# The depthwise convolution of a two-layer hybrid backbone wholly on VectorE, with a transposed first norm and norms tile by tile

## The chip, the cores and the metric

The kernel runs on one core of a Trainium2 chip. The metric is the device time of one execution in microseconds (us); lower is better. The core has TensorE (PE, matrix products into the PSUM banks), VectorE (DVE), ScalarE (ACT, activations), GpSimd (POOL) and SyncE (SP, here only a queue that issues DMAs). Each engine works through its own instructions in order and waits on semaphores for the others.

## What is computed

Two trunk layers over 256 latent tokens and 256 context tokens of width 1024. Each layer normalises and modulates both streams, projects them, runs gated linear attention (4 heads, two directions), neighbourhood attention (6 heads) and a convolution module side by side, mixes them with `w_out`, and ends with a mixture of 16 experts, two for each token. The parts that matter here:

```
def rmsnorm(x, g):
    y = xf * lax.rsqrt(jnp.mean(xf * xf, axis=-1, keepdims=True) + EPS)
    return (y * g)

hx = rmsnorm(x, g_mix[l]) * (1 + mx[1]) + mx[0]     # mx = silu(c) @ w_mod[l] + b_mod[l], six parts of 1024

def conv_module(u, w_dw, b_dw, ln_g, ln_b):          # CONV_K = 31 taps, CONV_WIDTH = 256 channels
    a, gate = jnp.split(u, 2, axis=-1)
    hcv = a * jax.nn.sigmoid(gate)
    hcv = lax.conv_general_dilated(hcv, w_dw, ..., feature_group_count=CONV_WIDTH) + b_dw
    return jax.nn.silu(layernorm(hcv, ln_g, ln_b))

aff = jax.nn.sigmoid((h @ router_w).astype(jnp.float32))   # 16 experts, then a choice of two
```

## The kernel before

Tokens stand in four tiles of 128 (tiles 0 and 1 latent, 2 and 3 context; `NT` = 4, `NX` = 2). Layer 1 needs only the latent tiles after its projections (`tiles_out`). Every engine has one long program, written in its order by hand; `did(..., key)` raises a named semaphore and `past(key)` is what another engine waits for. PSUM banks 4 to 6 are a ring of three that PE takes with `take`; a bank is free again when `emptied` says that DVE or ACT has read it. Weights pass through `dring`, three slots of 1.5 MB; SP waits for the slot to be released before the next load.

**Start.** SP loads the constants, then units of `w_mod` (1 MB each, four for a part of 1024 columns). `mod_unit` (L1752) multiplies them; `mod_out` (L1271) adds bias and gain on DVE. The two early parts (`MOD_EARLY`: scale, then shift) are written by POOL to DRAM (`modd`, L737) and read back, broadcast to all partitions, into `rows` (`first_rows`, L781). `norm` on DVE and `norm_act` on ACT then do for tiles 0 and 1 and, after that, for tiles 2 and 3: a sum of squares (`sumsq`, L483), the deviation of both tiles at once (`deviation`, L489; `stats`, L1152), and `apply` (L1161): two operations of 1024 columns. PE transposes the result (`turn_rows`, L1768) into `hT`, ACT and DVE write it as a high and a low half (`hTh`, `hTl`), and only then the projections begin.

**Projections.** 27 sub-jobs a layer (`sub_job`, L1785). For each, ACT makes a high half and DVE a low half of a slice of weights (`sub_high`, `sub_low`), and PE multiplies three pairs of halves over 8 slabs of 128 rows. The order in layer 0 begins with q and k.

**Attention stage.** `na(steps)` on PE, DVE and ACT walks through the heads and tiles of neighbourhood attention (24 steps in layer 0, 12 in layer 1). In one step n PE transposes the exponentials (`pt`, L1868), multiplies the scores of step n+2 (`scores`, L1855 and L1856), multiplies one or two late modulation units (L1760), does its share of convolution taps (`conv_tap`, L1883), and multiplies with the values (`no`, L1879). DVE copies `pt` (L1409), takes the maximum of step n+2 (L1400), does its taps (`tap`, L1419) and scales the result (`na_out`, L1416). Between these steps stand four groups (direction, head pair) of gated linear attention: `differences`, `scaled`, the states and two masked score matrices on DVE; `kt`, `kv`, scores and outputs on PE (L1904 to L1947).

**Convolution.** Channels are two tiles (`ct`). For channel tile 1 DVE accumulates 31 taps into `ca4`. For channel tile 0 ACT builds for each tap a diagonal matrix of its weights (`diag`, L1023), and PE multiplies it with the shifted input of every token tile (L1888), into the unused columns of banks 0 to 3 (`conv_acc`). The taps are shared out over the steps before the tail; `tail` then lets ACT take the sums out (`cevac`, L1047), and DVE and PE do the layernorm.

**End of a layer.** After `w_out` (`project`, L1982) `norm(l, "ffn", ...)` adds the residual for each tile (L1238, L1240) and normalises again in pairs. `router` (L1993) multiplies each transposed tile of 128 tokens, as weights, with the 16 columns of `rw` over 8 slabs (L2001). ACT takes the Sigmoid (L1082), DVE makes the routing tables, and the expert loop begins. After layer 1's experts `norm(DEPTH, "fin", ...)` gives the output.

```
for ml, (part, u) in share(mod_units(l), n, len(lst)):
    mod_unit(ml, part, u)
for j in taps_at(l, n):
    conv_tap(j)
...
def conv_tap(j):
    pe.wait_ge(*past("diag", l, j))
    for t in tiles_out(l):
        mm = pe.matmul(conv_acc(t), diag(j), cp4[:, 0, t // NX, at:at + P], ...)
```

## Time and profile before

| | us |
|---|---|
| median of 3 runs | 2009.97 (2006.13 to 2018.46) |
| the profiled execution, its own time | 2009.45 |
| its span in the trace | 2007.6 |

The span runs from the first to the last instruction of the trace; 1.85 us of the execution lie around it. Busy time is time in which an engine ran an instruction. Of PE the table of stages also gives the granted clock, as a share of 2.4 GHz (1.0 is the upper of two levels, 0.5 the lower), and of DMA the mean busy share of its 16 engines. Matrix products of float32 appear as two records for an instruction. "x16" counts records.

### The profile page before, as it was taken

The numbers are of one execution on the slowest core, as the hardware profiler recorded it, in microseconds if no ns is written. First come the engines' busy times: TensorE is split into PE (matmuls) and PEld (weight loads), VectorE is DVE, ScalarE is ACT, GpSimd is POOL, SyncE is SP. The second block draws the span as 40 slices with busy tenths as digits, with TensorE's granted clock in tenths as the row PEclk, the third lists the DMA queues.
The fourth block names the chain that finished last, engine by engine and source line by source line (L and its number), as shares of the span: only waits on it lengthen the run. The fifth ranks groups of instructions, "written<-read, shape, count | busy, mean of one in ns | idle before, by whom it ended". The sixth has DMA issues, their size and how long they took to land.

```text
span 2007.6 us, 50439 instructions
## 1 busy us (share of the span) xinstructions
PE 1716.1 (85%) x21836; PEld 1100.7 (55%) x21836; DVE 491.9 (25%) x959; ACT 315.4 (16%) x664; POOL 173.4 (9%) x300
## 2 busy tenths in 40 slices
PE   3799999795999997899978399998599997787983
PEld 1578677444566663466545388664456654443541
DVE  0434566634000000000000645663400000000002
ACT  1232322210000000000000433421110000000001
POOL 4300010100000000000000430000000000000000
PEclk9799998895999999999999699988699999999997
DMA  8652244670168999999998495348159999999995
GB/s 286 178 158 74 84 148 140 220 292 30 59 232 308 369 403 412 408 400 401 407 408 306 137 232 146 134 147 340 70 199 399 382 408 413 407 413 407 405 406 210
DMA packets 122951, 551.05 MB, mean 274 GB/s; under 512 B 18498, under 2 KB 46436, under 8 KB 73732
## 3 DMA queue, kind: packets, MB, share of 16 engines
q1 hardware_dynamic: 91092, 487.85, 62.2%
q0 software_dynamic: 17424, 49.67, 8.9%
q10 hardware_dynamic: 14368, 12.59, 2.1%
q8 instruction: 48, 0.79, 0.2%
q14 instruction: 19, 0.16, 0.0%
HBM read 520.98 MB, written 29.07 MB: 274 GB/s over the span
## 4 chain that ended last, share of the span: by engine, by line
PE 63%; DMA 22%; DVE 8%; ACT 2%; SPq 2%; issue 2%; ACTq 0%; POOL 0%; DVEq 0%; POOLq 0%
PE ps L2067 22%; DMA arena<-in_w_gate 11%; PE ps L2082 10%; DMA arena<-in_w_down 8%; PE ps L1809 7%; PE ps L1988 4%; PE ps L1803 4%; PE ps L1888 2%; PE ps L1760 2%; DMA dring<-in_w_mod 2%; PE ps L1856 2%; PE ps L2047 2%; PE ps L1879 1%; PE ps L2055 1%; SPq L672 1%
## 5 line engine op out<-in xcount | busy, mean ns | idle before, releaser
L2067 PE MATMUL ps<-arena 128*32 128x256 f32 x11264 | 644.3, 384 | 68.4 <-DMA arena<-in_w_gate 39.1
L2067 PEld LDWEIGHTS ps<-arena 128*32 128x32 f32 x11264 | 357.3, 111 | 339.8 <-DMA arena<-in_w_gate 57.4
L2082 PE MATMUL ps<-arena 128*32 128x256 f32 x5632 | 328.4, 382 | 30.5 <-DMA arena<-in_w_down 24.3
L2082 PEld LDWEIGHTS ps<-arena 128*32 128x32 f32 x5632 | 178.2, 110 | 157.6 <-issue 39.0
L1723 DVE TENSOR_TENSOR arena<-arena,ps 128x256 f32<-128x256 f32 x88 | 33.2, 418 | 805.2 <-ACT arena L1096 805.1
L1096 ACT ACTIVATE arena<-ps 128x256 f32<-128x256 f32 x88 | 29.0, 381 | 562.5 <-PE ps L2067 562.5
L851 POOL COPY idx<-idx 64x1 int32 x44 | 7.8, 177 | 989.3 <-PE ps L2047 989.3
L1717 DVE COPY arena<-ps 128x512 f32<-128x512 f32 x46 | 31.8, 692 | 249.0 <-PE ps L2047 249.0
L1988 PE MATMUL ps<-dring,arena 128*128 128x512 f32 x192 | 84.7, 602 | 2.2 <-ACT arena L1075 2.2
L1108 ACT COPY arena<-ps 128x256 f32<-128x256 f32 x88 | 28.5, 376 | 367.0 <-PE ps L2082 367.0
L1760 PE MATMUL ps<-dring,scol 128*32 128x256 f32 x768 | 64.6, 470 | 22.1 <-DMA dring<-in_w_mod 22.1
L1296 DVE TENSOR_TENSOR sub_lo<-dring,sub_hi 128x768 fp32r<-128x768 f32 (+2 forms) x49 | 50.5, 1033 | 128.7 <-ACT sub_hi L919 128.7
L1809 PE MATMUL ps<-hT_hi,sub_hi 128*128 128x512 f32 (+2 forms) x200 | 76.3, 382 | 3.9 <-DVE sub_lo L1296 3.2
L1775 PE MATMUL ps<-const,arena 128*128 128x128 f32 x112 | 25.3, 395 | 59.1 <-DVE arena L1182 27.8
L1809 PE MATMUL ps<-hT_lo,sub_hi 128*128 128x512 f32 (+2 forms) x200 | 75.7, 379 | 0.0
L1809 PE MATMUL ps<-hT_hi,sub_lo 128*128 128x512 f32 (+2 forms) x200 | 75.6, 378 | 0.0
L919 ACT CAST sub_hi<-dring 128x768 fp32r<-128x768 f32 (+2 forms) x49 | 43.6, 894 | 158.0 <-PE ps L1809 110.0
L1988 PEld LDWEIGHTS ps<-dring,arena 128*128 128x128 f32 x192 | 36.9, 194 | 48.3 <-issue 48.3
L2047 PEld LDWEIGHTS ps<-const,dring 64*128 64x128 f32 x368 | 47.4, 212 | 28.3 <-issue 18.1
L2047 PE MATMUL ps<-const,dring 64*128 64x64 f32 x368 | 53.8, 288 | 10.0 <-DMA dring<-h2l,idx 10.0
L1803 PE MATMUL ps<-sub_hi,hT_hi 128*128 128x384 f32 x176 | 60.4, 343 | 1.0 <-DVE sub_lo L1296 1.0
L1760 PEld LDWEIGHTS ps<-dring,scol 128*32 128x32 f32 x768 | 23.6, 127 | 66.5 <-issue 35.9
(257 smaller groups left out, 1760.5 us busy)
## 6 DMA issues: line engine op xcount, KB each, us to landing
arena<-in_w_gate SPq DMA_DIRECT2D x128, 1024.0 KB, 14.4
arena<-in_w_up SPq DMA_DIRECT2D x128, 1024.0 KB, 16.6
arena<-in_w_down SPq DMA_DIRECT2D x128, 1024.0 KB, 21.4
dring<-in_w_mod SPq DMA_DIRECT2D x48, 1024.0 KB, 5.6
dring<-in_w_in SPq DMA_DIRECT2D x12, 1536.0 KB, 11.9
yd<-arena ACTq DMA_DIRECT2D x176, 64.0 KB, 7.8
rows<-modd POOLq DMA_DIRECT2D x20, 512.0 KB, 5.8
dring<-in_w_out SPq DMA_DIRECT2D x4, 1536.0 KB, 8.0
```

Of the source, the lines that this page charges most:

```text
L919: did(act.copy(hi, src), "sub_hi", l, n)
L1296: did(dve.tensor_tensor(lo, src, hi.bitcast(F32), ALU.subtract), "sub_lo", l, n)
L1723: dve.tensor_tensor(hb3[:, j, :], hb3[:, j, :], psum[j][:, QW:2 * QW], ALU.mult).then_inc(s["mul"], 1)
L1760: mm = pe.matmul(macc[32 * g:32 * g + 32, 0:MW], scol[:, 2 * u + k, :], w[:, k * D + g * MW:k * D + (g + 1) * MW], start=(u, k) == (0, 0), ...
L1803: mm = pe.matmul(psum[t][:, 0:UW], h[:, kk, t * P:(t + 1) * P], w[:, k2, :], start=(kk, j) == (0, 0), stop=(kk, j) == (KD - 1, 2))
L1809: mm = pe.matmul(b[0:wd, 0:width], w[:, kk, :], h[:, kk, 0:width], start=(kk, j) == (0, 0), stop=(kk, j) == (KD - 1, 2))
L1856: mm = pe.matmul(b[:, 0:T - k0], nq3[r, h // 2, t * P:(t + 1) * P], nk3[r, h // 2, k0:T], start=not lat, stop=True, skip_group_check=True)
L1888: mm = pe.matmul(conv_acc(t), diag(j), cp4[:, 0, t // NX, at:at + P], start=j == 0, stop=False, skip_group_check=True)
L1988: mm = pe.matmul(b[:, :], hT3[:, kk, t * P:(t + 1) * P], slabs(("out", l, kk // 3))[:, (kk % 3) * D + c * 512:(kk % 3) * D + (c + 1) * 512 ...
L2047: mm = pe.transpose(psum[6][:, kk * U:(kk + 1) * U], xe[0:U, kk // 2 * 2 * P + kk % 2:(kk // 2 + 1) * 2 * P:2], ident[0:U, 0:U])
L2067: mm = pe.matmul(psum[j][32 * g:32 * g + 32, at:at + QW], xT3[:, kk, 32 * j:32 * j + 32], w[:, c * D + g * QW:c * D + (g + 1) * QW], start ...
L2082: mm = pe.matmul(psum[3 + j][32 * g:32 * g + 32, 0:QW], gT4[:, j, c, 32 * m:32 * m + 32], w[:, c * D + g * QW:c * D + (g + 1) * QW], start ...
```

## The change

- The 31 taps of channel tile 0 are done on DVE: `taps` holds (j, 0) and (j, 1) in turn for every j, 62 in a layer instead of 31. `conv_tap`, `diag`, `diagonals`, `conv_acc` and `cevac` are gone from PE and ACT.
- The first norm is transposed. x and ctx are loaded first; the eight early modulation units have space of their own in `arena` instead of ring slots. DVE writes x divided by its deviation (`xn`), PE transposes that into `xT0` before it multiplies the modulation units, and scale and shift are turned to columns on PE (`mcol`), with no way through DRAM. For each of 8 slabs DVE then scales and shifts both streams in place (`tensor_scalar`), ACT writes the high half and DVE the low half, and the first sub-job waits for each slab alone.
- `norm` and `norm_act` work tile by tile: residual, statistics, deviation and `apply` of a tile, then the transposed halves of the tile before.
- The router holds pairs of `rw` slabs as weights (32 columns, four column groups side by side), streams the 128 tokens, and leaves four partial sums on different partitions; ACT copies them (`logits_T`) and one product with a 0/1 matrix `wanted` adds them. The products of tile 3 alone follow its transposes.
- The order of loads on SP changes with it: q/k weights between the two early parts, `rw` and `rbias` later; the `cpad` memset of layer 0 waits for the last low half; in layer 1 the two gate evacuations (`conv_gate`) stand later in ACT's order.

```diff
-            def deviation(s):
-                act.wait_ge(*past("nvar", l, which, s))
-                sl = slice(28 + 2 * s, 30 + 2 * s)
-                did(act.activation(stat[:, sl], stat[:, sl], ACT.Sqrt), "nstd", l, which, s)
+            def deviation(t):
+                act.wait_ge(*past("nvar", l, which, t))
+                did(act.activation(stat[:, 28 + t:29 + t], stat[:, 28 + t:29 + t], ACT.Sqrt), "nstd", l, which, t)
...
-            sumsq(0)
-            sumsq(1)
-            deviation(0)
...
-            elif len(tiles) > 2:
-                sumsq(2)
-                turned(0)
-                sumsq(3)
-                turned(1)
-                deviation(1)
-            if which != "fin":
-                turned(tiles[-2])
-                turned(tiles[-1])
-
...
+            else:
+                for t in tiles:
+                    sumsq(t)
+                    deviation(t)
+                    if t and which != "fin":
+                        turned(t - 1)
+                if logits:
+                    logits(0)
+                if which != "fin":
+                    turned(tiles[-1])
+                if logits:
+                    logits(1)
...
+        def logits_T(t):
+
+            at = 8 + 2 * t if t < 3 else 6
+            return rt[:, at:at + 2, :].rearrange("p a b -> p (a b)")
...
+            def early_load(m):
+                part = MOD_EARLY[m][1]
+                for u in range(MU):
+                    sp.dma_start(early_slot(m * MU + u).rearrange("p (k n) -> p k n", k=2),
+                                 io["w_mod"][0, u * 256:(u + 1) * 256, part * D:(part + 1) * D].rearrange("(p k) n -> p k n", k=2)
+                                 ).then_inc(*dma(f"early{m * MU + u}"))
+
...
-            for pu in early[ND:]:
-                mod_load(0, pu)
+                sp.dma_start(xres[:, 2 * s:2 * s + 2, :], src.rearrange("b (t p) d -> p (b t) d", p=P)).then_inc(*dma(f"xin{s}"))
+            early_load(0)
...
                 if l == 0:
-                    sp.wait_ge(*past("rows_mix1", 0))
                     dense_load(("in", l, "qk"), wide(w[:, C_QK:C_QK + UW]))
+                    early_load(1)
...
-                    conv_gate(n)
-                    sub_high(n + 2)
+                    if n == 0:
+                        sub_high(2)
+                    else:
+                        conv_gate(0)
+                        sub_high(3)
+                        conv_gate(1)
...
+                    for kk in range(KD):
+                        act.wait_ge(*past("h1col", kk))
+                        did(act.copy(hTh[:, kk, :], xT0[:, kk, :]), "ht_hi", l, kk)
...
-                def diagonals(n):
-
-                    for j in taps_at(l, n):
-                        if j >= NDG:
-                            act.wait_ge(*past("tapped", l, j - NDG))
-                        did(act.activation(diag(j), ident, ACT.Identity, scale=ccol[:, 0, j:j + 1]), "diag", l, j)
...
-                    if part == 0:
-                        act.wait_ge(*past("tapped", l, CK - 1))
-                        act.wait_ge(*past("group_done", l, *GROUPS[-1]))
-                        for t in tiles_out(l):
-                            did(act.activation(ca4[:, 0, t // NX, t % NX * P:(t % NX + 1) * P], conv_acc(t), ACT.Identity,
-                                               bias=ccol[:, 0, CK:CK + 1]), "cevac", l, t)
...
+                def logits(part):
+
+                    ts = tiles_out(l)[-1:] if part else tiles_out(l)[:-1]
+                    act.wait_ge(*past("w_full", "lt", l, part))
+                    for t in ts:
+                        did(act.copy(logits_T(t), macc[:, t * P:(t + 1) * P]), *(("w_act", "lt", l, part) if t == ts[-1] else ()))
...
-                elif len(tiles) > 2:
-                    ready(2)
-                    turned(0)
-                    ready(3)
-                    turned(1)
-                    stats(1)
-                    apply(2)
-                    apply(3)
-                if which != "fin":
-                    turned(tiles[-2])
-                    turned(tiles[-1])
+                    for t in tiles[NX:]:
+                        turned(t)
+                else:
+                    for t in tiles:
+                        ready(t)
+                        stats(t)
+                        apply(t)
+                        if t and which != "fin":
+                            turned(t - 1)
+                    if which != "fin":
+                        turned(tiles[-1])
...
-            for ml, part in MOD_EARLY:
+            for s_ in range(2):
+                for t in (2 * s_, 2 * s_ + 1):
+                    dve.wait_ge(*past("sumsq", 0, "mix", t))
+                var = stat[:, 28 + 2 * s_:30 + 2 * s_]
+                did(dve.tensor_scalar(var, stat[:, 24 + 2 * s_:26 + 2 * s_], 1.0 / D, EPS, ALU.mult, ALU.add), "nvar", 0, "mix", s_)
+                dve.wait_ge(*past("nstd", 0, "mix", s_))
+                did(dve.reciprocal(var, var))
+                own()
+                for t in (2 * s_, 2 * s_ + 1):
+                    did(dve.tensor_scalar(hT[:, t * D:(t + 1) * D], xres[:, t, :], stat[:, 28 + t:29 + t], None, ALU.mult), "xn", t)
+            for t in range(NT):
+                did(dve.tensor_copy(xT0[:, 4:8, t * P:(t + 1) * P],
+                                    full("xt", t, 1)[:, :].rearrange("p (k n) -> p k n", k=4)), "w_dve", "xt", t, 1)
+
+            def mod_columns(m):
+
                 for u in range(MU):
-                    mod_out(ml, part, u)
+                    mod_out(*MOD_EARLY[m], u)
+                b = full("mcol", m)[:, 0:2 * P].rearrange("p (i g q) -> p i g q", i=2, g=4)
+                did(dve.tensor_copy(mcol[:, m, :, :].rearrange("p (g i) s -> p i g s", g=4), b[:, :, :, 0:2]), "w_dve", "mcol", m)
+
+            mod_columns(0)
...
-                    norm(l, "mix", range(NT), combine(l - 1))
+                    def low(kk):
+                        dve.wait_ge(*past("ht_hi", l, kk))
+                        did(dve.tensor_tensor(hTl[:, kk, :], xT0[:, kk, :], hTh[:, kk, :].bitcast(F32), ALU.subtract), "ht_lo", l, kk)
+
                     sub_low(0)
                     sub_low(1)
+                    mod_columns(1)
+                    for t in range(NT):
+                        dve.wait_ge(*emptied("xt", t, 0))
+                    for kk in range(KD):
+                        for s_ in range(2):
+                            x = xT0[:, kk, s_ * SEQ:(s_ + 1) * SEQ]
+                            did(dve.tensor_scalar(x, x, mcol[:, 0, kk, s_:s_ + 1], mcol[:, 1, kk, s_:s_ + 1], ALU.mult, ALU.add),
+                                *(("h1col", kk) if s_ else ()))
+                        if kk:
+                            low(kk - 1)
+                    low(KD - 1)
+                    mark("rows_used", l, "mix", 1)
                 else:
...
                     sub_low(0)
                     sub_low(1)
@@ -1393,7 +1445,7 @@
                 own()
 
                 lst = na_list(l)
-                taps = [(j, 1) for j in range(CK)]
+                taps = [(j, ct) for j in range(CK) for ct in range(2)]
 
...
+            for t in range(NT):
+                pe.wait_ge(*past("xn", t))
+                for c in range(2):
+                    b = take(pe, "xt", t, c)
+                    for kk in range(4):
+                        mm = pe.transpose(b[:, kk * P:(kk + 1) * P], hT[:, t * D + (4 * c + kk) * P:t * D + (4 * c + kk + 1) * P], ident)
+                    full(mm, "xt", t, c)
...
+            for m, (ml, part) in enumerate(MOD_EARLY):
                 for u in range(MU):
                     mod_unit(ml, part, u)
+                b = take(pe, "mcol", m)
+                pe.wait_ge(*past("modrow", ml, part))
+                row = mod_rows(ml, part)[0]
+                for i in range(2):
+                    mm = pe.transpose(b[:, i * P:(i + 1) * P], row[:, i * P:(i + 1) * P], ident)
+                full(mm, "mcol", m)
 
             def turn_rows(l, which, t):
...
-                        for j in taps_at(l, n):
-                            conv_tap(j)
...
-                def conv_tap(j):
-
-                    pe.wait_ge(*past("diag", l, j))
-                    for t in tiles_out(l):
-                        at = t % NX * P + j
-                        mm = pe.matmul(conv_acc(t), diag(j), cp4[:, 0, t // NX, at:at + P], start=j == 0, stop=False, skip_group_check=True)
-                    mm.then_inc(*up("tapped", l, j))
...
-                    for kk in range(KD):
-                        mm = pe.matmul(psum[0][:, t * E:(t + 1) * E], hT3[:, kk, t * P:(t + 1) * P], rw[:, kk, :],
-                                       start=kk == 0, stop=kk == KD - 1)
-                    if t == tiles_out(l)[-1]:
-                        full(mm, "lg", l)
+                    for u in range(2):
+                        for g in range(4):
+                            pair = rw[:, 4 * u + g // 2 * 2:4 * u + g // 2 * 2 + 2, :].rearrange("p k e -> p (k e)")
+                            mm = pe.matmul(macc[32 * g:32 * g + 2 * E, t * P:(t + 1) * P], pair,
+                                           hT3[:, 4 * u + g, t * P:(t + 1) * P], start=u == 0, stop=u == 1, skip_group_check=True)
+                    return mm
+
+                def router_sum(t):
+
+                    return pe.matmul(psum[0][:, t * E:(t + 1) * E], logits_T(t), wanted[:, :], start=True, stop=True)
...
+                    pe.wait_ge(*past("rw", 1))
+                    router(0)
+                    router(1)
+                    turn_rows(l, "ffn", 2)
...
-                for t in tiles_out(l)[-2:]:
-                    router(t)
+                    pe.wait_ge(*past("rw", 1))
+                    turn_rows(l, "ffn", 0)
+                full(router(ts[-2]), "lt", l, 0)
+                turn_rows(l, "ffn", ts[-1])
+                pe.wait_ge(*emptied("lt", l, 0))
+                full(router(ts[-1]), "lt", l, 1)
+                pe.wait_ge(*past("y_free", l, ts[-1], 1))
+                for t in ts[:-1]:
+                    router_sum(t)
+                pe.wait_ge(*emptied("lt", l, 1))
+                full(router_sum(ts[-1]), "lg", l)
```

## Rows read from the trace of the kernel before

**Rows 1.** The page's part 1: busy us, share of the span, instructions.
```profile
PE 1716.1 (85%) x21836; PEld 1100.7 (55%) x21836; DVE 491.9 (25%) x959; ACT 315.4 (16%) x664; POOL 173.4 (9%) x300
```
**Rows 2.** Table of stages: stretch, length, busy us by engine, PE clock, DMA share, GB/s.
```profile
0.00:73.00 73.00, 24.67 (x169) 12.08 (x169) 18.38 (x26) 14.45 (x23) 27.79 (x56) 0.83 0.79 264
...
217.50:372.00 154.50, 148.90 (x1472) 103.97 (x1472) 97.80 (x211) 45.23 (x126) 12.23 (x22) 0.92 0.44 144
...
493.00:1107.00 614.00, 565.41 (x9512) 332.25 (x9512) 38.60 (x88) 46.69 (x121) 29.45 (x53) 0.98 0.86 338
...
1263.00:1362.00 99.00, 92.85 (x886) 64.15 (x886) 67.73 (x173) 34.20 (x100) 7.24 (x13) 0.90 0.44 146
...
1444.00:1980.00 536.00, 475.74 (x7920) 273.91 (x7920) 28.80 (x60) 39.11 (x101) 22.72 (x41) 0.99 0.94 373
```
**Rows 3.** The chain that ended last, at the start: start us, length, what.
```profile
32.00 11.20 DMA dring<-in_w_mod
...
48.39 3.76 DMA rows<-modd
...
72.86 47.36 PE ps L1809 x192
```
**Rows 4.** The table of windows, a stretch of the start (columns as in rows 2).
```profile
10.00:15.00 5.00, 2.74 (x24) 1.07 (x28) 0.00 (x0) 0.00 (x0) 5.00 (x11) 1.00 1.05 381
```
**Rows 5.** Timeline of PE, attention of layer 0: start, length, line, shapes, records.
```profile
272.40 1.12 PE L1856 MATMUL ps<-arena 64*128 64x512 f32 x2
...
274.45 2.05 PE L1888 MATMUL ps<-arena 128*128 128x128 f32 x16
...
284.44 2.07 PE L1856 MATMUL ps<-arena 64*128 64x512 f32 x2
```
**Rows 6.** Groups of DVE's instructions, all of the span: busy us, mean ns.
```profile
L1427 DVE SCALAR_TENSOR_TENSOR arena<-arena,ccol 128x512 f32<-128x512 f32 x30 | 22.4, 746 | 0.4
...
L1427 DVE SCALAR_TENSOR_TENSOR arena<-arena,ccol 128x256 f32<-128x256 f32 x30 | 14.5, 482 | 0.8
```
**Rows 7.** Timeline of DVE, attention of layer 0.
```profile
265.05 0.69 DVE L1483 TENSOR_TENSOR arena<-arena 128x512 f32<-128x512 f32 x1
265.65 0.69 DVE L1484 TENSOR_TENSOR arena<-arena 128x512 f32<-128x512 f32 x1
...
274.24 1.53 DVE L1427 SCALAR_TENSOR_TENSOR arena<-arena,ccol 128x512 f32<-128x512 f32 x2
```
**Rows 8.** The table of windows, parts of both attention stages (columns as in rows 2).
```profile
234.00:262.10 28.10, 26.97 (x306) 19.28 (x299) 19.97 (x41) 9.35 (x25) 2.46 (x5) 0.97 0.39 122
262.10:296.90 34.80, 34.73 (x344) 24.53 (x344) 21.82 (x45) 9.35 (x25) 3.13 (x6) 0.90 0.46 152
296.90:327.80 30.90, 30.90 (x332) 23.06 (x332) 21.29 (x46) 8.71 (x25) 2.22 (x4) 0.89 0.42 136
327.80:354.60 26.80, 26.80 (x313) 19.95 (x312) 16.95 (x40) 4.88 (x16) 3.14 (x6) 0.94 0.49 158
...
1311.70:1333.60 21.90, 20.89 (x200) 14.14 (x200) 14.40 (x37) 6.73 (x21) 2.23 (x4) 0.84 0.38 122
```
**Rows 9.** Timeline of all engines, from the last projection to the routing of layer 0.
```profile
455.44 0.70 DVE L1238 TENSOR_TENSOR ps<-ps,rows 128x512 f32<-128x512 f32 x1 [5.45 <-PE ps L1988]
...
461.56 1.97 PE L1775 MATMUL ps<-const,arena 128*128 128x128 f32 x8 [3.59 <-DVE arena L1182]
...
468.34 6.85 PE L2001 MATMUL ps<-rw,arena 128*128 128x16 f32 x32
...
469.19 1.28 ACT L1082 ACT_TABLE_LOAD   x1
475.23 0.22 ACT L1082 ACTIVATE rt<-ps 128x64 f32<-128x64 f32 x1 [4.75 <-PE ps L2001]
```
**Rows 10.** Timeline of all engines, the final norm.
```profile
1999.03 1.06 ACT L483 ACTIVATE rt<-xres 128x1024 bf16<-128x1024 f32 x1 [2.83 <-DVEq L1144]
...
2001.93 2.48 DVE L1166 SCALAR_TENSOR_TENSOR arena<-xres,stat,rows 128x1024 f32<-128x1024 f32 x2
```

181 lines of the change are left out of this document (95 added, 86 removed).

## Prediction

> **What bounds the kernel now.** I read the busy shares first: PE works 85% of the span and DVE a quarter [rows 1], an average over very different stages. So I cut the span into stages [rows 2]. The two expert stages, of which the first is shown, take 57% of the span; PE and the weight DMAs fill them, and nothing in the diff touches their loop, so I leave their length alone. What can move is the start (0 to 73 us), the two attention stages (217.5 to 372 and 1263 to 1362), and the short serial stretches: norms, routing, the end.
>
> In the start the chain of waits [rows 3] shows a modulation unit landing as the last of eight at 43.2, then the row goes to DRAM and back, then come norm and transposes one behind the other, with the first projection product at 72.86. DMA moves 381 GB/s there [rows 4].
>
> In attention PE is busy 148.9 of 154.5 us in layer 0 and 92.9 of 99 in layer 1, DVE 97.8 and 67.7 [rows 2]. PE is the bound and DVE has room, less of it than the whole-kernel 25% suggests.
>
> **The convolution, 31 taps for channel tile 0 in each layer.** It leaves PE and ACT and goes to DVE. In layer 0 two taps on PE are one row of 16 records, 2.05 us [rows 5]: 1.0 us a tap. On DVE a tap lasts 746 ns at 512 columns and 482 ns at 256 (layer 1) [rows 6]. What counts in a queue is the spacing. Two taps in a row last 1.53 us: the second depends on the first, so they stand 0.78 apart. Two independent tensor_tensor of 512 start at 265.05 and 265.65, 0.60 apart at 0.69 each [rows 7]: some 0.085 of each overlaps the next. In the new order taps of the two channel tiles alternate and are independent. Bounds for a spacing are therefore 0.60 and 0.78; I take 0.746 - 0.085 = 0.66, and for layer 1 0.482 - 0.085 = 0.40.
>
> The Trainium skill ("VectorE: DVE Perf Modes", The DRAIN you can't avoid) says that the next operation does not start until the pipe has emptied, and that leaving semaphores out does not help. The starts of [rows 7] speak against it here; by it the alternating taps would stand 0.78 apart and the layer 0 gain below would be 10 instead of 15.
>
> The four windows of layer 0 in [rows 8] each hold 7 taps (56 PE records). PE loses 6.9 us in each, so needs 21.2, 27.9, 24.0 and 19.9. DVE's 19.97, 21.82, 21.29 and 16.95 busy rise by 14 x 0.66 - 7 x 0.746 = 4.0, and I add 0.5 for gaps: 24.5, 26.3, 25.8, 21.4. The larger of each pair sums to 24.5 + 27.9 + 25.8 + 21.4 = 99.6, against 120.6 now: 21 saved at best. The engines hand work back and forth (DVE copies a transposed score, PE multiplies it, DVE scales), and now both are about full, so each will sometimes wait for the other. I charge 1.5 us a window: **-15**. Bounds: -21, and -5 if the charge is 4 us.
>
> In layer 1 a tap is half as wide on PE, 0.5 us. The window shown [rows 8] (21.9 us, 7 taps, clock 0.84) goes on PE to 21.9 - 3.6 = 18.3, on DVE to 14.4 + 14 x 0.40 - 7 x 0.482 + 0.5 = 17.1: about 3.5 saved. The layer's 31 taps make 4.4 such windows: 15 at best. There are only two attention steps between two gated groups to overlap with, and 7 taps instead of 3.4 now stand in each step ahead of na_out. I take half: **-8** (bounds -15 and 0). ACT loses 31 small activations and the conv_acc evacuations per layer, work that lay beside PE: nothing.
>
> **The first norm.** The last modulation unit must still land first. In front of it the SP queue now carries the constants (0.94 MB), x and ctx (2.1), eight units (8.4) and the q/k weights (1.6), 13.0 MB: at 381 GB/s 34 us, plus 2 us of issue and some 1.6 MB of GpSimd's own loads, 4 us: 40. It is 43.2 now [rows 3]; with narrower w_in packets in the way I take 43. Statistics, xn and the 32 transposes of x lie under those loads (x and the constants are 3.0 MB, there by about 11 us). From the landing on: the unit's products 1 to 2 us, one DVE sum, two transposes, one small copy: about 4 us, so the first slab is scaled at 47. Then for each of 8 slabs DVE does two half-width tensor_scalar and one subtraction of 0.60 [rows 7]; the pair is bounded by a full-width operation, so 1.05 to 1.2 a slab, and PE follows by slab. The first sub-job ends at about 57. Now it starts at 72.86, and eight take 47.36 [rows 3], 5.9 each: it ends near 79, or 81 as it begins at the lower clock (0.83 over the start [rows 2]). All later jobs shift with it: **-22** (bounds -16 and -26). What hides the rest is DMA; if the landing slips by 5 us, all of that shows.
>
> **Router and norms by tile.** In layer 0 the last projection product is ready at 455.44 and the Sigmoid over the logits runs at 475.23 [rows 9]: 19.8 us. Between lie the statistics of a pair, tile 2's apply ahead of tile 3's, and 32 router records of 128-column weights, 6.85 us. Afterwards, for the last tile alone: residual twice 0.7, square 1.15, three small steps 0.7 (my allowance), apply 2.5 (two operations of 1024 columns, as wide as those of [rows 10]), transposes 1.97 [rows 9], copy 0.7. Its router product is 16 records with 32-column weights; the trace has none of that width here. Bounds are nothing and half of the 32-record row, 3.4; I take 1.9. Then a logits copy of 0.4 and the Sigmoid's table load 1.28, hidden under router products now [rows 9] and bare afterwards: 12.1 in all. **-7.6** (bounds -4 and -9.5). In layer 1 the same with one tile less in front of it, three quarters: **-6**.
>
> The layer 1 mix norm by tile starts its first transposes some 1.5 us earlier; but its gate is evacuated later, and tile 2's transposes need that bank: **-1** (0 to -3).
>
> The final norm gets longer. Now both tiles' residuals are done, then one square at 1999.03 and the two results at 2001.93, 2.48 for the two [rows 10]. Afterwards tile 1's three residual operations wait behind tile 0's statistics and result (1.1 of square, 1.28 of table load, 0.6 of small steps, 1.24 of result: about 4.3 us later), and its own result takes half of 2.48 with the table already loaded (-1.28 - 1.24): **+2** (0 to +3).
>
> **Sum.** -22 - 15 - 8 - 7.6 - 6 - 1 + 2 = -57.6. The profiled execution took 2009.45 (span 2007.6 and 1.85 around it), the median is 2009.97, half a microsecond apart. Forecast: 2009.5 - 57.6 = **1952**.
>
> **The rivals.**
> 1. *DVE takes over as the bound in attention.* For it: after the change DVE needs as much as PE in three of four windows. Against it: a step's taps stand where DVE now waits for PE. If the charge is 4 us a window and layer 1 gives nothing, 10 and 8 us are lost from the sum: 1970. The drain rule (1957) lies between. Chance 0.22.
> 2. *Better than the sum.* Attention at its floors (-21 and -13) and the start at -25: 14 us more, 1938. For it: the layer 1 window shown ran at a clock of 0.84, so its taps cost PE more than 0.5 each. Chance 0.15.
> 3. *The change does little.* The start stays DMA-bound with the landing at 55 or later, since 13 MB must come first on one queue (start -9), and attention gives nothing (-23 lost): 2009.5 - 57.6 + 36 = 1988, up to 2010 with a later landing. Chance 0.08.
> 4. *The other side: the clock.* Dense 128x128 products leave PE, and it gets idle moments. After a stretch of narrow products the clock already falls to its lower level (1.2 GHz): two score products take 2.07 us there and 1.12 at 2.4 GHz [rows 5], and that window's granted clock is 0.90 [rows 8]. If attention ran wholly at that level, PE's 118 and 77 us without taps would become about 224 and 146: 70 + 47 slower than now, less 35 saved elsewhere, 2092. It decides from where rather more than half of PE's attention time is at the low level; in layer 0 the granted 0.92 [rows 2] stands for a sixth of its time. Chance 0.05. The Trainium skill ("TensorE: Matmul & The Clock Gate", HAM oscillation) tells of such falls after PE idles between bursts; the gaps expected here are under 2 us.
>
> **How the numbers follow.** The forecast's case has 0.50 and its own range is 1942 to 1965. Rival 1 reaches to 1980, rival 2 down to 1932. Range 1932 to 1982, which leaves out the most of rivals 3 and 4 and the tails. About 1% is what a measurement of this kernel tells from no change: faster is under 1990. Faster 0.88, same 0.07, slower 0.05.
>
> **What would show it.** Start: the first projection product before 50 us, the second sub-job's start at 57. Attention: stage lengths near 138 and 91 us, DVE busy near 115 and 77 us; independent taps 0.66 and 0.40 apart; the granted clock not below 0.85. Router: last product to Sigmoid 12 us. End: a longer last stretch by 2. The expert stages unchanged within 2 us each. The forecast is wrong if DVE waits for PE and PE for DVE by more than 4 us in a window, if the landing of the last early modulation unit is later than 48, or if an expert stage changes length.

## The result, and the profile after

Before: 2009.97 us (median of 7 runs, 2006.13 to 2018.46). After: **1992.41 us** (median of 7 runs, 1978.77 to 1998.74), ratio to before **0.9896**, 95% interval 0.9864 to 0.9928. The forecast was 1952 with a range of 1932 to 1982; the kernel gained a third of what was forecast and the time lies outside the range, also short of the 1990 from which the prediction would have called it faster. The profiled execution took 1987.37 us (span 1985.5), one of the quicker of the seven; the trace differences below add up to its span, 22.1 us under that of before, and the medians lie 17.6 apart.

Page of the changed kernel, part 1 (answers to [rows 1]):

```profile
PE 1699.4 (86%) x21480; PEld 1066.5 (54%) x21480; DVE 525.2 (26%) x1055; ACT 299.1 (15%) x610; POOL 170.1 (9%) x292
```

PE lost 356 instructions and only 16.7 us of busy time. The table of stages shows where (columns as in [rows 2]; the second and fourth row are the attention stages from the first score product to the first product with w_out, the third and fifth the experts):

```profile
0.00:50.97 50.97, 20.01 (x173) 11.60 (x173) 12.64 (x30) 13.66 (x21) 21.04 (x43) 0.80 0.96 333
196.17:381.74 185.57, 161.81 (x1339) 103.25 (x1337) 137.84 (x286) 45.27 (x108) 15.57 (x28) 0.74 0.45 150
476.87:1085.50 608.63, 563.37 (x9504) 331.13 (x9504) 34.59 (x72) 46.68 (x121) 28.30 (x51) 0.99 0.87 340
1233.29:1354.58 121.29, 102.16 (x830) 64.96 (x829) 88.74 (x225) 30.99 (x79) 8.34 (x15) 0.78 0.45 153
1418.00:1956.80 538.80, 481.85 (x7920) 274.46 (x7920) 28.81 (x60) 39.11 (x101) 22.72 (x41) 0.98 0.93 372
```

The same two attention stages in the kernel before, cut at the same instructions:

```profile
217.46:399.36 181.90, 163.12 (x1587) 113.19 (x1585) 119.54 (x255) 55.28 (x143) 15.54 (x28) 0.90 0.46 154
1259.11:1375.92 116.81, 103.62 (x954) 70.97 (x953) 78.35 (x194) 40.41 (x112) 9.17 (x17) 0.88 0.47 159
```

In layer 0 PE has 248 records fewer (31 taps, 8 records each), and the stage takes 3.7 us *more*. Its granted clock went from 0.90 to 0.74, in layer 1 from 0.88 to 0.78. With two levels of the clock, 0.74 means 52% of the stage at 1.2 GHz ((1 - 0.74) / 0.5), some 96 us against 36 before. So PE's busy time in the stage fell by 1.3 us only (163.1 to 161.8), where the 31 taps had cost it some 31; its idle time, the length less the busy time, rose by 5.0 (18.8 to 23.8).

PE's timeline shows the fall and the stay (start, length, line, tiles, shapes, records, idle time before):

```profile
208.66 1.22 PE L1928 MATMUL ps<-arena,const 128*128 128x256 f32 x2 [2.14 <-ACT arena L1016]
209.81 2.07 PE L1929 MATMUL ps<-arena 64*128 64x512 f32 x2
...
227.22 3.09 PE L1986 MATMUL ps<-arena 64*64 64x64 f32 x56
...
245.17 1.93 PE L1816 MATMUL ps<-dring,scol 128*32 128x256 f32 x16
...
248.80 3.67 PE L2001 MATMUL ps<-arena 128*128 128x96 f32 x16
252.26 1.57 PE L2005 MATMUL ps<-arena 128*128 128x192 f32 x8
...
255.69 1.07 PE L1816 MATMUL ps<-dring,scol 128*32 128x256 f32 x16
```

After waits of 1.67 and 2.14 us PE's two score products (L1929) take 2.07 instead of 1.12, and everything stays at the lower level for some 44 us, though PE hardly idles in it. The dense 128x96 products of L2001 still run at it (3.67 us; at the full clock, later in the stage, the same 16 records take 1.98). In the 128x192 products of L2005 behind them the full clock comes back, and the 16 modulation records, 1.93 at 245.17, take 1.07 again. The table of windows of the changed kernel (6 us each) has the same in one column, the clock being the third number from the right:

```profile
213.00:219.00 6.00, 4.93 (x26) 3.88 (x18) 4.98 (x11) 1.08 (x3) 0.00 (x0) 0.50 0.52 175
219.00:225.00 6.00, 6.00 (x28) 2.79 (x26) 4.73 (x9) 0.78 (x2) 0.00 (x0) 0.50 0.07 7
...
243.00:249.00 6.00, 6.00 (x28) 3.06 (x28) 3.59 (x7) 0.78 (x2) 2.23 (x4) 0.50 0.38 126
249.00:255.00 6.00, 6.00 (x32) 5.58 (x32) 4.65 (x11) 0.00 (x0) 0.00 (x0) 0.72 0.96 314
255.00:261.00 6.00, 5.88 (x50) 3.11 (x52) 4.12 (x10) 1.36 (x3) 0.00 (x0) 1.00 0.46 152
```

The kernel before falls as well, at 229, 283 and 314 us (and at 345 for 3 us), but is back within 7 us each time. Its table of windows around the first two falls:

```profile
229.00:235.00 6.00, 5.05 (x21) 1.63 (x21) 1.68 (x3) 2.48 (x10) 0.00 (x0) 0.50 0.05 22
235.00:241.00 6.00, 4.93 (x39) 4.49 (x36) 3.10 (x8) 0.95 (x3) 0.00 (x0) 0.93 0.54 175
...
283.00:289.00 6.00, 5.93 (x27) 2.28 (x26) 3.44 (x7) 2.58 (x7) 0.00 (x0) 0.56 0.01 3
289.00:295.00 6.00, 6.00 (x46) 4.33 (x46) 2.64 (x6) 0.91 (x3) 1.60 (x3) 0.88 0.54 176
```

The changed kernel's falls stand at the same places of the program and last 44, 20 and 17 us (each worked out from such windows, (1 - clock) / 0.5 of their length). So the falls are not new; the stays are longer. The first of the three follows a wait of PE, of 2.14 us in both kernels. The other two come behind the small 64x64 products of the gated attention, in the changed kernel with waits of 1.22 and 0.29 us between, in the kernel before with none. There PE goes from these products into the lower clock without idling, and comes out of it in or just behind a step's taps (L1888):

```profile
280.73 2.07 PE L1924 MATMUL ps<-arena 64*64 64x64 f32 x56
282.73 0.66 PE L1868 MATMUL ps<-const,arena 128*128 128x128 f32 x4
...
288.31 2.08 PE L1888 MATMUL ps<-arena 128*128 128x128 f32 x8
...
292.14 1.12 PE L1856 MATMUL ps<-arena 64*128 64x512 f32 x2
```

The score products between them, at 284.44, are in [rows 5] with 2.07.

Where the 22.1 us of the two traces come from, by the starts of the same instructions:

| stretch | forecast | measured |
|---|---|---|
| start to first score product of layer 0 | -22 | -21.3 |
| attention, layer 0 | -15 | **+3.7** |
| w_out and routing to first gate_up product, layer 0 | -7.6 | -4.5 |
| experts, mix norm and projections up to layer 1's scores | -1 | -3.7 |
| attention, layer 1 | -8 | **+4.5** |
| w_out and routing, layer 1 | -6 | -4.7 |
| experts of layer 1 and the end | +2 | +4.0 |
| sum | -57.6 | -22.0 |

### The profile page after: what moved, and what is told of

Its sections match the earlier page's. It is cut to its first block, busy times and chain, and to the rows that moved or that the text cites. A ratio compares the mean times of both kernels' runs of the same rounds, so it can differ in the third digit from the quotient of the medians.

```text
span 1985.5 us, 49728 instructions
## 1 busy us (share of the span) xinstructions
PE 1699.4 (86%) x21480; PEld 1066.5 (54%) x21480; DVE 525.2 (26%) x1055; ACT 299.1 (15%) x610; POOL 170.1 (9%) x292
## 4 chain that ended last, share of the span: by engine, by line
PE 61%; DMA 22%; DVE 10%; SPq 3%; issue 2%; ACT 2%; ACTq 0%; POOL 0%; DVEq 0%; POOLq 0%
PE ps L2140 22%; DMA arena<-in_w_down 13%; PE ps L2155 11%; DMA arena<-in_w_gate 7%; PE ps L1881 6%; PE ps L2050 4%; PE ps L1873 4%; PE ps L1929 2%; PE ps L2120 2%; PE ps L1816 2%; PE ps L1950 1%; DVE arena L1479 1%; DMA arena<-in_w_mod 1%; PE ps L2128 1%; SPq L598 1%
## 5 line engine op out<-in xcount | busy, mean ns | idle before, releaser
L1479 DVE SCALAR_TENSOR_TENSOR arena<-arena,ccol 128x512 f32<-128x512 f32 (+1 forms) x120 | 66.3, 612 | 0.2
L1950 PE MATMUL ps<-arena 128*128 128x64 f32 x240 | 45.1, 343 | 23.2 <-DVE arena L1461 23.1
L1950 PEld LDWEIGHTS ps<-arena 128*128 128x128 f32 x240 | 39.8, 248 | 43.6 <-issue 21.9
## 6 DMA issues: line engine op xcount, KB each, us to landing
arena<-in_w_mod SPq DMA_DIRECT2D x8, 1024.0 KB, 17.6
```

The lines of the kernel that those rows point to most:

```text
L1479: did(dve.scalar_tensor_tensor(ca4[:, ct, 0:n, :], cp4[:, ct, 0:n, j:j + SEQ], ccol[:, ct, j:j + 1], ca4[:, ct, 0:n, :], ALU.mult, ALU.add ...
L1950: mm = pe.matmul(b[:, 0:DH], na_pt(n % 2)[:, j * P:(j + 1) * P], nv3[:, t0 + j, h * DH:(h + 1) * DH], start=j == 0, stop=j == len(js) - 1)
```

## The experiments

The theory: the taps were useful for more than their result. Without them PE, once its clock has fallen, works on at 1.2 GHz. Rivals: VectorE, now with 138 us of work in the stage, or the hand-over between the engines eats the gain; or the turned first norm and the norms by tile cost something in attention. All ratios are to the kernel before, run beside it on the same chip; kernels of different experiments often ran on different chips, so they are compared by their ratios.

### The convolution put back; the convolution alone

First edit: the changed kernel, with `diagonals`, `taps_at`, `conv_tap`, the conv_acc banks and the evacuations of the kernel before.

```diff
-                taps = [(j, ct) for j in range(CK) for ct in range(2)]
+                taps = [(j, 1) for j in range(CK)]
...
+                        for j in taps_at(l, n):
+                            conv_tap(j)
```

> The changed kernel with only the convolution put back: channel tile 0 on PE with diagonals from ACT, as before; the transposed first norm, the norms by tile and the new router stay. Theory A (clock: without the dense 128x128 tap products PE falls to its lower clock in attention and stays there): the granted clock over the attention stage of layer 0 returns from 0.73 to about 0.92 and that of layer 1 from 0.76 to about 0.9; the way from the first score product to the first w_out product of layer 0 goes back from 185.5 to about 182 us, layer 1's attention gets about 4 us shorter; in all 8 us less than the changed kernel, some 1977 us of span. Theory B (the convolution on DVE gained what was forecast, and something else in the change, the order of loads or of the norms, costs attention its time): this kernel is slower than the changed one by 15 to 23 us, and its attention stage of layer 0 is longer than 185 us.

Second edit: the reverse in the kernel before (taps of both channel tiles on VectorE, nothing else).

> The kernel before with only the convolution moved to DVE: 62 taps a layer on DVE, no diagonals, first norm, norms and router as before. Theory A (clock): granted clock 0.7 to 0.8 in both attention stages, each about 4 us longer than before, so 2007.6 + 8 = about 2016 us of span. Theory B (the convolution gains, something else in the change eats it): both attention stages shorter, 15 and 8 us, about 1985 us.

Measured: with the convolution put back 1981.44 us, ratio 0.9873 (0.9854 to 0.9892); with it alone moved **2025.98, ratio 1.0069** (1.0043 to 1.0096). So the move by itself makes the kernel slower, by 14 us by the ratio and 17 by the medians, where 23 were to be gained, and the whole gain of the change is in its other parts. Within the changed kernel the move costs less: 0.9896 with it and 0.9873 without, 5 us, and the intervals overlap. Layer 0's stage, first with the convolution put back, then with it alone moved:

```profile
196.44:381.72 185.28, 166.60 (x1587) 116.26 (x1585) 119.63 (x255) 55.23 (x143) 15.62 (x28) 0.88 0.45 150
```

```profile
218.25:408.87 190.62, 168.08 (x1338) 107.53 (x1337) 137.99 (x286) 45.28 (x108) 15.60 (x28) 0.70 0.44 147
```

The second row, at a clock of 0.70, has 249 records fewer than the kernel before (168.08 busy against 163.12), and PE is busy for longer. In the first the clock came back, but not the length: 185.28 where 182 was expected, against 181.90 at 0.90 before. Its idle time is that of before (18.7), its busy time 3.5 us longer with the same records, and it spends 7 us more at the lower clock (44 against 37); that fits an effect of the other parts that goes through the clock as well.

### Useless products at the taps' place

Both kernels are the changed one with products whose result nobody reads. First: as many and as large as the taps were.

```diff
                             mod_unit(ml, part, u)
+                        if n < na_before_tail(l):
+                            for j in share(range(CK), n, na_before_tail(l)):
+                                for t_ in tiles_out(l):
+                                    pe.matmul(psum[t_][:, GWID:GWID + P], ident, cst("before"), start=False, stop=False, skip_group_check=True)
                         b = take(pe, "no", l, h, t)
```

> The changed kernel plus as many products on PE as the convolution had there (31 times one 128x128x128 float32 product for each token tile and layer, at the same places), of constants, into PSUM columns that nothing reads; nothing waits for them. They add work and no result. Theory A (clock): the dense products keep the clock up, so the added 31 and 16 us of PE work cost nothing: granted clock back near 0.9 in both stages, and a time equal to the changed kernel or some us less (1975 to 1986 us of span). Theory C (what costs is the handing back and forth between a full DVE and PE, with the clock only a sign of it): 31 and 16 us of added work on a PE that is 93% busy lengthen the stages, 2005 us or more.

Second: 8 small ones of zeros in bf16 in each step.

```diff
+                        if n < na_before_tail(l):
+                            for j in range(8):
+                                pe.matmul(psum[0][:, GWID:GWID + P], zeros[:, 0:P], zeros[:, 0:P], start=False, stop=False, skip_group_check=True)
```

> The changed kernel plus 8 small products of zeros (bf16, 128x128x128) in each attention step ahead of the value product, into PSUM columns that nothing reads: about 0.5 to 0.8 us of PE work a step, a third of what the taps took. Theory A (clock): if these count as activity, the clock is up again and the attention stages get shorter by 5 to 15 us in layer 0 and 3 to 8 in layer 1, 1965 to 1980 us of span; if they don't count, the clock stays near 0.75 and the stages get longer by up to 10 us. Theory C (handing back and forth): longer by what is added, some 15 us.

Measured: 1981.26 us, ratio 0.9868 (0.9847 to 0.9889), and **1968.82, ratio 0.9801** (0.9785 to 0.9818). More work for PE made the kernel faster than 1992.41 (0.9896): by 6 us by the ratios and 11 by the medians with the large filling, where the intervals overlap, and by 19 and 24 with the small one, where they don't. That speaks against VectorE as the bound that ate the gain: its work is the same in all of them. The stage of layer 0 with the small filling:

```profile
194.72:375.33 180.61, 158.01 (x1482) 102.36 (x1481) 137.71 (x286) 45.25 (x108) 15.61 (x28) 0.80 0.46 155
```

144 products more than the changed kernel, 3.8 us less busy. Its first stay at the lower clock, behind the same wait of 2.14 us, lasts 7 us instead of 44:

```profile
207.00:213.00 6.00, 5.79 (x30) 2.37 (x30) 2.46 (x4) 0.94 (x4) 0.00 (x0) 0.53 0.00 0
213.00:219.00 6.00, 4.93 (x46) 3.15 (x45) 5.23 (x13) 0.59 (x1) 0.00 (x0) 1.00 0.52 175
```

Behind the 64x64 products the clock still falls, for 17, 17 and 7 us. The first of these stays, here with a wait of 1.44 ahead of it:

```profile
227.28 1.11 PE L1941 MATMUL ps<-const,arena 128*128 128x128 f32 x4 [1.44 <-DVE arena L1559]
...
229.18 2.07 PE L1929 MATMUL ps<-arena 64*128 64x512 f32 x2
...
233.05 1.03 PE L1949 MATMUL ps<-zeros 128*128 128x128 bf16 x8
...
247.71 1.12 PE L1929 MATMUL ps<-arena 64*128 64x512 f32 x2
```

### What kind of filling, and what the move is worth beside it

Third kernel with filling: the 8 products with a quarter of the weight columns.

```diff
-    pe.matmul(psum[0][:, GWID:GWID + P], zeros[:, 0:P], zeros[:, 0:P], ...
+    pe.matmul(psum[0][0:32, GWID:GWID + P], zeros[:, 0:32], zeros[:, 0:P], ...
```

> The changed kernel with the same 8 products by zeros in each attention step as in the run that took 1968.8, but with 32 weight columns instead of 128: as many instructions, as many moving columns, a quarter of the array. In the low stretches of the changed kernel PE was busy 6.00 of 6.00 us, much of it with 32-column products, so being busy can't be what keeps the clock. If the width of the products is what counts, nothing comes back: 1990 to 2000, granted clock of layer 0's attention stage at 0.74 or less. If any product in that place does it (the rival), the time is that of the 128-column filling, 1965 to 1973, with 0.80.

Measured 1967.15 (1961.37 to 1977.11), ratio 0.9807 (0.9772 to 0.9842): the expectation missed and its rival holds. At 8 products a step the width didn't matter.

Fourth: 8 of 128 columns more, ahead of the wait for the scores.

```diff
+                        if n < na_before_tail(l):
+                            for j in range(8):
+                                pe.matmul(psum[0][:, GWID:GWID + P], zeros[:, 0:P], zeros[:, 0:P], ...
                         pe.wait_ge(*emptied("s", l, h, t))
```

> The filling of 8 products of 128 columns a step, and 8 more ahead of PE's wait for the scores (16 a step, 18 steps in layer 0 and fewer in layer 1). Clock theory: with one filling the stage of layer 0 still stood at 0.80, with low windows of 6 to 12 us around each gated group; a second filling just where PE waits for ACT takes part of them away, clock of the stage 0.84 or more and 1956 to 1966 in all. Rival: what it costs PE (8 products last 0.6 us at the high clock, so 11 us in layer 0 where PE doesn't wait) eats it, 1970 to 1980.

Measured 1965.37, ratio 0.9789 (0.9763 to 0.9816). The clock of layer 0's stage was 0.91, its length 169.5. In time it can't be told from the single filling.

Fifth: the convolution back on PE, and the filling of 8.

> The changed kernel with the convolution of channel tile 0 back on PE and ACT, and 8 zero products a step: its distance to the kernel with the convolution on VectorE and the same filling (1968.8) is what the move is worth once the clock is looked after. By the prediction's terms (15 and 8) this one takes 1968.8 + 23 = 1992 at an equal clock; as it has taps and filling its clock will be higher (0.90 or more in the stage), which gives some back: 1976 to 1986. Rival: at a good clock the taps' place costs nothing, DVE being the bound in attention: 1964 to 1972.

Measured **1994.48, ratio 0.9917** (0.9893 to 0.9942), higher than expected: 9 us by the ratios and 13 by the medians above the same kernel without filling. Where the clock is at 0.88 already (0.89 with the filling), filling only costs. With filling in both, the convolution on VectorE is 0.011 of the time better (0.9917 against 0.9801 and 0.9807), 22 to 23 us; that holds some of the filling's price, as PE has no room for it when the taps are there.

Sixth: the filling of 8, and in the final norm both tiles' residuals first.

```diff
+                elif which == "fin":
+                    for t in tiles:
+                        ready(t)
+                    for t in tiles:
+                        stats(t)
+                        apply(t)
                 else:
```

> The filling of 8 zero products a step, and in the final norm the residuals of both tiles ahead of the statistics again, as in the kernel before (the deviations stay one by one). The prediction charged 2 us for the new order; if that is its price, the last stretch from the last transfer of the experts is 26.8 instead of 28.7 us and the time 1966.8. Rival: the stretch is set by the second table load and the two square roots one behind the other, and stays at 28.5 or more.

Measured **1964.29, ratio 0.9787** (0.9768 to 0.9805), 22 us by the ratios and 28 by the medians under the changed kernel; the best found, but not to be told from the kernels at 0.9789 to 0.9807. Its two attention stages, whose program is that of the single filling above, on another chip, ran at the best clock of the single fillings and show what the move gives there:

```profile
194.73:363.85 169.12, 145.54 (x1482) 94.13 (x1481) 137.09 (x286) 45.28 (x108) 15.56 (x28) 0.88 0.48 165
1219.91:1333.98 114.07, 95.62 (x903) 61.12 (x901) 88.28 (x225) 31.00 (x79) 8.49 (x16) 0.87 0.48 163
```

This is the plainest evidence for the clock. The same instructions as in the row of 180.61 us, with the same 1482 records, take 169.12, at 0.88 instead of 0.80. And beside the changed kernel PE's idle time is the same (23.6 us against 23.8); all that is gone is busy time, 145.5 against 161.8. It also says how far one trace goes: the stage of a single program can differ by 11 us between two executions.

### Place, amount and width

> The same 8 zero products of 128 columns in each attention step, but behind the step's last products instead of ahead of PE's wait for the copied scores. Theory of the amount (more products for PE after it came out of a wait bring the clock back, wherever they stand in the step): as with the filling ahead of the wait, 1958 to 1972, granted clock of layer 0's stage 0.80 or more. Rival, the theory of the gap (they help because they shorten the idle time of the wait they stand in front of): here they stand in front of other, shorter waits, so 1978 to 1992 and a clock near 0.75.

> 2 zero products in each step instead of 8, ahead of the same wait. If the clock goes by how much there is, most of the effect is lost: 1980 to 1992, clock of layer 0's stage 0.74 to 0.78. If a few are enough to break the low stretch (rival), 1960 to 1970 with 0.80 or more, and a little better than 8, as they cost PE a quarter.

Edits: the first stands behind the step's last product (`full(mm, "no", l, h, t)`), the second has `range(2)`. Measured 1983.52, ratio 0.985 (0.9814 to 0.9886), and 1979.95, ratio 0.9847 (0.9807 to 0.9888). By their ratios both lie between the changed kernel (0.9896) and 8 ahead of the wait (0.9801), but their intervals overlap with both. For the first the clock of layer 0's stage is that of the filling ahead (0.80) and the time falls in the rival's range; what the products cost PE there was not separated. For the second the clock (0.78) and the time are those of the first theory, most of the effect lost. Neither place nor amount is shown clear of the noise.

> The two findings together: 8 zero products of 32 columns ahead of each of the two waits of a step, and the residuals of both tiles ahead of the statistics in the final norm. By the run with two fillings (1965.4, ratio 0.9789) and the one with the final norm in pairs (1964.3 against 1967 to 1969 with the new order: 3 us) the ratio should be 0.977, 1960 to 1964. Rival: both effects lie under the same noise of the clock and nothing adds: 0.979 to 0.981.

Edit: both fillings with 32 columns, and the final norm with both tiles first. Measured 1975.52, ratio 0.9825 (0.9803 to 0.9848): outside both forecasts, and slower than the kernels it was put together from. So the pair was run again on one chip, with 128 columns and with 32, beside the final norm's edit alone:

> 8 zero products of 128 columns ahead of each of a step's two waits, and the final norm with both tiles' residuals first: the same as the run that took 1975.5 (ratio 0.9825), but with the whole array instead of a quarter of it. If the width counts after all where there are 16 products a step, this one is 0.976 to 0.980 (1960 to 1969) on the same chip as the narrow one, with a clock of 0.89 or more in layer 0's stage. Rival: width never counted and the kernels scatter by some 6 us among themselves; then both have the same ratio within 0.002.

> 8 zero products of 32 columns ahead of each of the two waits, and the final norm with both tiles first, on the same chip as the kernel with 128 columns: 0.981 to 0.984 (1972 to 1978) if the width counts at 16 a step. If it doesn't, within 0.002 of the wide one's ratio, near 0.979.

> The changed kernel, no filling, with only the final norm's residuals of both tiles ahead of the statistics. From the landing of the last weighed row (the first scaling on ACT) to the end the changed kernel takes 20.5 us or so; the prediction charged its order with 2: here 18 to 18.5, and 1990.4 or the ratio 0.9886 in all. By the run with filling and this order, which took 15.9 from there to the end against 19.5, it is worth 3.5: 1989, ratio 0.988. Rival of the clock theory's: a time under 1975 here would say that the filling was not what helped in the run of 1964.3.

Measured 0.9794 (0.9774 to 0.9814) with 128 columns, 0.9834 (0.9815 to 0.9853) with 32, and 1988.13, ratio 0.9886 (0.9865 to 0.9906) for the final norm alone. At 16 products a step the wide ones have the better ratio, with intervals that just part; but layer 0's clock is 0.86 in both, where 0.89 was expected of the wide ones, and in layer 1 the narrow ones have the shorter stage (120.4 against 122.0). At 8 no difference was seen, so the role of the width stays open. The final norm's edit alone leaves attention as it was: no time under 1975, so the filling it was. That is also the one comparison with and without filling known to be of one chip: 0.9794 against 0.9886, 18 us. Its two stages, with the same program there as the changed kernel's:

```profile
194.95:385.52 190.57, 165.83 (x1331) 108.55 (x1337) 137.92 (x286) 45.43 (x108) 15.56 (x28) 0.70 0.44 147
1240.07:1357.26 117.19, 95.01 (x827) 61.48 (x829) 88.42 (x225) 30.98 (x79) 8.33 (x15) 0.83 0.47 158
```

Set side by side, the stages of layer 0 with the convolution on VectorE and at most 8 products of filling go by the clock almost alone: 190.6 at 0.70 (twice, in kernels with a different start), 185.6 at 0.74, 179.8 at 0.78, 180.6 and 179.7 at 0.80, 170.7 at 0.86, 169.1 at 0.88. With 16 products this no longer holds: at 0.86 and 0.87 these kernels took 176.8 to 179.8, as the products themselves cost PE time, and the two kernels with the same wide filling differ by 7 us between two traces (169.5 at 0.91, 176.8 at 0.86).

The end, ACT's timeline from the first scaling of the weighed rows on; first the changed kernel:

```profile
1966.03 1.15 ACT L910 ACTIVATE arena<-arena,stat 128x1024 f32<-128x1024 f32 x1 [10.86 <-DMA arena<-yd,rti]
...
1973.67 0.20 ACT L497 ACTIVATE stat<-stat 128x1 f32<-128x1 f32 x1
1979.25 1.06 ACT L492 ACTIVATE rt<-xres 128x1024 bf16<-128x1024 f32 x1 [5.38 <-DVEq L1162]
```

then with both tiles' residuals first:

```profile
1967.84 1.15 ACT L910 ACTIVATE arena<-arena,stat 128x1024 f32<-128x1024 f32 x1 [10.63 <-DMA arena<-yd,rti]
...
1977.13 0.20 ACT L497 ACTIVATE stat<-stat 128x1 f32<-128x1 f32 x1 [1.67 <-DVE stat L1173]
1977.43 1.06 ACT L492 ACTIVATE rt<-xres 128x1024 bf16<-128x1024 f32 x1
```

From the scaling to the end of the span it is 19.5 us in the changed kernel (1985.5 - 1966.03) and 16.0 with the edit (1983.8 - 1967.84); the kernel before took 17.7 (2007.6 - 1989.87). In the new order ACT stands idle for 5.38 us, until DVE has done tile 1's residual behind tile 0's result.

## Why the prediction was wrong

**The step that failed** is "PE loses 6.9 us in each, so needs 21.2, 27.9, 24.0 and 19.9" in the windows of attention: it took PE's remaining work to run at the clock at which it ran beside the taps. PE's busy time in layer 0's stage fell by 1.3 us instead of some 31, in layer 1's by 1.5 (103.6 to 102.2) instead of some 15. In its place layer 0's stage came out +3.7 for -15, layer 1's +4.5 for -8, together 31.2 of the 35.6 us missing between the sum (-57.6) and the two traces (-22).

**At an equal clock** the terms can be read off. From 190.6 at 0.70 and 169.1 at 0.88, 1.2 us a hundredth, a stage at before's 0.90 would take 166.7 (an estimate along a line through two traces of different kernels, the filling's own cost neglected); the prediction says 181.9 - 15 = 166.9. By this estimate layer 0's term was about right in size, with a condition that the change itself took away. The 6 us charged for the hand-over were about right as well: PE's idle time is 5 us longer. In layer 1 the line from 121.3 at 0.78 to 114.1 at 0.87 gives 113.3 at 0.88, a gain of 3.5 and not 8: that term was too large by itself. There PE's idle time rose by 5.9 us (13.2 to 19.1), and stands at 18.5 with the better clock.

**The rivals.** What happened is rival 4 in a lesser degree. It named the mechanism and where it decides ("rather more than half of PE's attention time is at the low level"): measured are 52% and 44%, and the stages are a few us longer than before. It got 0.05 and a price only for the whole of attention at 1.2 GHz; the middle, where the gain is just eaten, had no time of its own and wasn't in the range. The rows to see it in were there: [rows 5] shows the score products at 2.07, and layer 0's four windows of [rows 8], each with its taps, stand at 0.89 or more, so the clock came back soon. The prediction read the fall rightly, as one after narrow products, but then weighed the idle moments and not what would bring the clock back. Rival 1 isn't it: in layer 0 PE waits for DVE's L1461 15.4 us (before, for the same copy, 13.4) and DVE for PE's L1929 19.4, but the stage shortens by 16 with the same DVE work as soon as the clock holds. The gaps, which were expected to stay under 2 us, are 1.67 and 2.14 long where the first fall follows; the one of 2.14 was there before the change as well. The Trainium skill ("TensorE: Matmul & The Clock Gate", A second HAM failure mode: psum-queue depth-cycling) tells of a kernel in which PE idles shortly but often between groups and the clock swings between its two levels. The trace agrees in part: two of the falls shown here follow waits of 1.44 and 2.14 us, but the one at 283 us of the kernel before follows none. Why the clock falls behind the 64x64 products, and what in the products of 128 rows and columns brings it back, no run separated.

**The convolution on DVE.** Independent taps were to follow each other by 0.66, DVE's busy time in the two shorter stretches to be 115 and 77 us; over the whole stages it went from 119.5 to 137.8 and from 78.4 to 88.7, 0.59 and 0.33 for each of the 31 taps that came to it. DVE's timeline of the changed kernel has three and four taps in a row:

```profile
212.59 2.07 DVE L1479 SCALAR_TENSOR_TENSOR arena<-arena,ccol 128x512 f32<-128x512 f32 x3
...
245.96 2.73 DVE L1479 SCALAR_TENSOR_TENSOR arena<-arena,ccol 128x512 f32<-128x512 f32 x4
```

From three to four they grow by 0.66: right. In layer 1, where six take 2.46 and seven 2.85, it is 0.39 (0.40 forecast). The Trainium skill ("VectorE: DVE Perf Modes", The DRAIN you can't avoid) says that the next operation does not start until the pipe has emptied, and adds that one that is not held starts earlier. The prediction took up only the first half; these rows, 0.66 apart at 0.746 each, agree with the second.

**The start**: the mechanism right, the steps up to 3 us late. The last early modulation unit landed at 45.1 (forecast 43), the first slab was scaled at 48.7 (47), the first projection product came at 50.97 (before 50 was the sign), and a slab costs DVE 1.25 where 1.05 to 1.2 was forecast. The chain of waits of the changed kernel runs through the slabs:

```profile
52.07 0.65 DVE arena L1401 x2
52.72 0.60 DVE hT_lo L1390
```

So the second sub-job starts at 59.95 and not at 57. Before it started at 81.23, where the prediction counted with 79 or 81; with 57 that would have been 24 us. That the first score product came 21.3 us earlier, so near to -22, owes something to luck.

**Router and norms by tile**: the mechanism right, the size too large. From the end of the last product with w_out (437.79, the first row below) to the Sigmoid it is 15.1 us (12.1 forecast, though its terms add up to 12.0; 19.8 before, as in [rows 9]), a gain of 4.7 and not 7.6:

```profile
424.75 13.04 PE L2050 MATMUL ps<-dring,arena 128*128 128x512 f32 x30
...
438.87 0.69 DVE L1253 TENSOR_TENSOR ps<-ps,rows 128x512 f32<-128x512 f32 x1
...
447.90 1.97 PE L1845 MATMUL ps<-const,arena 128*128 128x128 f32 x8
...
450.64 0.65 PE L2062 MATMUL ps<-arena,rw 128*32 128x128 f32 x16 [0.77 <-ACT arena L508]
451.21 1.06 PE L2068 MATMUL ps<-wanted,rt 128*128 128x16 f32 x8
...
451.62 1.28 ACT L1100 ACT_TABLE_LOAD   x1
452.92 0.22 ACT L1100 ACTIVATE rt<-ps 128x64 f32<-128x64 f32 x1
```

The 16 router products with 32-column weights took 0.65 (1.9 was taken). Two terms were missing. DVE begins the last tile's residual only at 438.87, 1.1 us after the product. The other is in front of the last tile's transposes: tile 2's router products run from 446.89 to 447.90, held up by the copy of L1209 that DVE does only after tile 3's apply. The table load is bare, as said. In layer 1 the stretch with w_out lost 4.7 (-6).

**Mix norm and end**: from the last product of layer 0's experts to the first transpose of the mix norm it is 2.2 us less, to the first projection product 1.5 (-1). The stretch up to layer 1's scores lost 3.7 in all; where the rest of it went wasn't looked into. The end has the +2 by its mechanism: 19.5 against 17.7. The experts of layer 1 took 2.1 us more, at the edge of the 2 that were allowed them; no run looked into it.

## What to carry to other kernels

Work that is taken from PE in a stretch of narrow products and short waits may have been what brought its clock back. Before pricing such a move, look in the timeline for the same instruction at two durations, and for what PE was doing when the short one returned. A fall need not come from a wait: in the kernel before two of three came behind small products without one. Where a gain doesn't come, a handful of products of zeros ahead of PE's wait is a cheap test, and here was worth about 1% by itself; where the clock stood at 0.88 already they only cost (half a per cent). Give a rival with a continuous cause a price in the middle, not only at its end.

## What the runs showed that was not expected

- PE stayed at 1.2 GHz for some 44 us while it was busy 6.00 of 6.00 us in most windows, and fell to it at 283 us of the kernel before without a wait.
- 8 bf16 products of zeros a step, with 128 or with 32 weight columns, brought the whole kernel to a ratio of 0.9801 and 0.9807; 2 a step gave 0.9847, between these and no filling, with an interval that reaches both.
- The changed kernel's seven runs spread over 20 us, and they go by the clock: 1978.77 with a mean clock of 0.918, 1987.37 with 0.914, 1998.74 with 0.906. The kernel before spreads over 3.7 to 12.3 us in its five series of 7 or 11 runs.
- Residuals of both tiles first and then statistics by tile is 3.5 us shorter at the end than all by tile, and 1.7 shorter than the pairs of before.
